# Splitting the S5 loop into scan and output parts, with two buffers per channel tile

### Which function is being tuned?

```python
def _s5_branch(u, A_re, A_im, log_dt, B_re, B_im, C_re, C_im, D_skip, w_glu, b_glu):
    ...
    bu_r = jnp.einsum('gnp,blgp->blgn', B_re.astype(jnp.float32), uf)
    bu_i = jnp.einsum('gnp,blgp->blgn', B_im.astype(jnp.float32), uf)
    b_r = coef_r * bu_r - coef_i * bu_i
    b_i = coef_r * bu_i + coef_i * bu_r
    ...
    _, _, s_r, s_i = lax.associative_scan(_complex_combine, (a_r, a_i, b_r, b_i), axis=1)
    y = (jnp.einsum('gpn,blgn->blgp', C_re.astype(jnp.float32), s_r)
         - jnp.einsum('gpn,blgn->blgp', C_im.astype(jnp.float32), s_i)
         + D_skip.astype(jnp.float32).reshape(SSM_GROUPS, SSM_GROUP) * uf)
    y = jax.nn.gelu(y.reshape(bsz, L, SSM_WIDTH))
    y = y * jax.nn.sigmoid(y @ w_glu.astype(jnp.float32) + b_glu.astype(jnp.float32))
    return y.astype(u.dtype)
```

### Which lines change?

WB, KT, SA and Sbf get a second copy, picked by ct % 2. `s5_main_b` is split into `s5_scan` and `s5_c` (outputs and gelu), and the loop calls the scan of ct, `s5_main_a` of ct + 1, `s5_c` of ct, `s5_prep` of ct + 2. To make room, Ta and Tb move to the place of CNr and CNi, behind a new barrier, Q2 and Q4 go, and G1 and G2 have one buffer each. Lines that only rename a key or a buffer in the same way are left out below.

```diff
@@ -514,17 +514,19 @@
...
-        Ta = [Sb.take([128, TM, 32], F32) for _ in range(2)]
-        Tb = [Sb.take([128, TM, 32], F32) for _ in range(2)]
-        WBr = Sb.take([128, TM, 128], BF16)
-        WBi = Sb.take([128, TM, 128], BF16)
-        KT = Sb.take([128, TM, 128], BF16)
-        SA = [Sb.take([128, 4, 2, NM + 1], F32) for _ in range(2)]
-        Q1, Q2, Q3, Q4 = [Sb.take([128, 4, NM], F32) for _ in range(4)]
-        Sbf = Sb.take([128, 4, 2, NM + 1], BF16)
+        P.barrier()
+        Sal = Region(arena, RD_.start, RD_.start + 8192)
+        Ta = [Sal.take([128, TM, 32], F32) for _ in range(2)]
+        Tb = [Sal.take([128, TM, 32], F32) for _ in range(2)]
+        WBr2 = [Sb.take([128, TM, 128], BF16) for _ in range(2)]
+        WBi2 = [Sb.take([128, TM, 128], BF16) for _ in range(2)]
+        KT2 = [Sb.take([128, TM, 128], BF16) for _ in range(2)]
+        SA = [Sb.take([128, 4, 2, NM + 1], F32) for _ in range(4)]
+        Q1, Q3 = [Sb.take([128, 4, NM], F32) for _ in range(2)]
+        Sbf2 = [Sb.take([128, 4, 2, NM + 1], BF16) for _ in range(2)]
         ysf = Sb.take([128, L], F32)
-        G1 = [Sb.take([128, 512], F32) for _ in range(2)]
-        G2 = [Sb.take([128, 512], F32) for _ in range(2)]
+        G1 = [Sb.take([128, 512], F32) for _ in range(1)] * 2
+        G2 = [Sb.take([128, 512], F32) for _ in range(1)] * 2
...
@@ -557,7 +559,10 @@
...
         def s5_main_a(ct):
             bs_ = 4 * (ct % 2)
-            for ri, (Bt, WB, wk) in enumerate(((BtR, WBr, 'WBr'), (BtI, WBi, 'WBi'))):
+            cb_ = ct % 2
+            WBr, WBi, KT, Sbf = WBr2[cb_], WBi2[cb_], KT2[cb_], Sbf2[cb_]
+            sb_ = 2 * cb_
+            for ri, (Bt, WB, wk) in enumerate(((BtR, WBr, ('WBr', cb_)), (BtI, WBi, ('WBi', cb_)))):
...
@@ -580,27 +585,30 @@
...
             P.act(lambda e: e.activation(out=KT[:, 1:TM, :].rearrange("p a b -> p (a b)"), in_=psY[:, 128:TM * 128], func=AF.Copy),
-                  reads=['ps0', 'ps1', 'ps2', 'ps3'], writes=['KT'])
+                  reads=['ps0', 'ps1', 'ps2', 'ps3'], writes=[('KT', cb_)])
...
             ci_ = 0
-            P.act(lambda e: e.activation(out=SA[0][:, :, :, 1:NM + 1],
+            P.act(lambda e: e.activation(out=SA[sb_][:, :, :, 1:NM + 1],
                                          in_=psS.rearrange("p (a c) -> p a c", a=4)[:, :, 0:2 * NM].rearrange("p a (b c) -> p a b c", b=2), func=AF.Copy),
-                  reads=['ps4', 'ps5', 'ps6', 'ps7'], writes=sa_keys(0))
-        def s5_main_b(ct):
+                  reads=['ps4', 'ps5', 'ps6', 'ps7'], writes=sa_keys(sb_))
+        def s5_scan(ct):
             bs_ = 4 * (ct % 2)
+            cb_ = ct % 2
+            WBr, WBi, KT, Sbf = WBr2[cb_], WBi2[cb_], KT2[cb_], Sbf2[cb_]
+            sb_ = 2 * cb_
             ci_ = 0
             for s_ in range(NS):
                 d = 1 << s_
                 n_ = NM - d
-                cur, nxt = SA[ci_], SA[1 - ci_]
+                cur, nxt = SA[sb_ + ci_], SA[sb_ + 1 - ci_]
                 for sp_ in range(4):
                     st = 4 * ct + sp_
                     mr = MUR[:, s_, st:st + 1]
...
@@ -609,19 +617,24 @@
...
-                P.pool(lambda e, nxt=nxt, cur=cur, d=d: e.tensor_copy(out=nxt[:, :, :, 1:1 + d], in_=cur[:, :, :, 1:1 + d]), reads=sa_keys(ci_), writes=[('SA', 1 - ci_, 'r', 'h'), ('SA', 1 - ci_, 'i', 'h')])
+                          reads=kc_ + ['MUI', ('Q3', sp_)], writes=[('SA', sb_ + 1 - ci_, 'i', sp_)])
+                P.pool(lambda e, nxt=nxt, cur=cur, d=d: e.tensor_copy(out=nxt[:, :, :, 1:1 + d], in_=cur[:, :, :, 1:1 + d]), reads=sa_keys(sb_ + ci_), writes=[('SA', sb_ + 1 - ci_, 'r', 'h'), ('SA', sb_ + 1 - ci_, 'i', 'h')])
                 ci_ = 1 - ci_
-            kfin = sa_keys(ci_)
-            P.act(lambda e, fin=SA[ci_]: e.activation(out=Sbf, in_=fin, func=AF.Copy), reads=kfin, writes=['Sbf'])
+            kfin = sa_keys(sb_ + ci_)
+            P.act(lambda e, fin=SA[sb_ + ci_]: e.activation(out=Sbf, in_=fin, func=AF.Copy), reads=kfin, writes=[('Sbf', cb_)])
+        def s5_c(ct):
+            bs_ = 4 * (ct % 2)
+            cb_ = ct % 2
+            WBr, WBi, KT, Sbf = WBr2[cb_], WBi2[cb_], KT2[cb_], Sbf2[cb_]
+            sb_ = 2 * cb_
...
@@ -645,17 +658,21 @@
...
+                P.act(lambda e, csl=csl, gb=gb: e.activation(out=G1[gb], in_=ysf[:, csl], func=AF.Square), reads=['ysf'], writes=[('G1', 0)])
+                ts_('dve', G1[gb], G1[gb], 0.044715, 1.0, ALU.mult, ALU.add, [('G1', 0)], [('G1', 0)])
+                tt_('dve', G1[gb], G1[gb], ysf[:, csl], ALU.mult, [('G1', 0), 'ysf'], [('G1', 0)])
+                P.act(lambda e, gb=gb: e.activation(out=G2[gb], in_=G1[gb], func=AF.Sigmoid, scale=2.0 * math.sqrt(2.0 / math.pi)), reads=[('G1', 0)], writes=[('G2', 0)])
+                tt_('dve', ygT[:, ct, csl], G2[gb], ysf[:, csl], ALU.mult, [('G2', 0), 'ysf'], [('ygT', ct, c4)])
         s5_prep(0)
+        s5_main_a(0)
+        s5_prep(1)
         for ct in range(4):
-            s5_main_a(ct)
+            s5_scan(ct)
             if ct + 1 < 4:
-                s5_prep(ct + 1)
-            s5_main_b(ct)
+                s5_main_a(ct + 1)
+            s5_c(ct)
+            if ct + 2 < 4:
+                s5_prep(ct + 2)
...
@@ -666,8 +683,8 @@
...
-                P.act(lambda e, oc=oc, pb=pb, gb=gb: e.activation(out=G2[gb], in_=ps[pb], func=AF.Sigmoid, bias=bglu[:, oc:oc + 1]), reads=['ps%d' % pb, 'bglu'], writes=[('G2', gb)])
-                tt_('dve', ysT[:, oc, csl], G2[gb], ygT[:, oc, csl], ALU.mult, [('G2', gb), ('ygT', oc, c4)], [('ysT', oc, c4)])
+                P.act(lambda e, oc=oc, pb=pb, gb=gb: e.activation(out=G2[gb], in_=ps[pb], func=AF.Sigmoid, bias=bglu[:, oc:oc + 1]), reads=['ps%d' % pb, 'bglu'], writes=[('G2', 0)])
+                tt_('dve', ysT[:, oc, csl], G2[gb], ygT[:, oc, csl], ALU.mult, [('G2', 0), ('ygT', oc, c4)], [('ysT', oc, c4)])
...
```

More of the change, by code:

```diff
@@ L582, in s5_main_a @@
             P.act(lambda e: e.activation(out=KT[:, 1:TM, :].rearrange("p a b -> p (a b)"), in_=psY[:, 128:TM * 128], func=AF.Copy),
-                  reads=['ps0', 'ps1', 'ps2', 'ps3'], writes=['KT'])
+                  reads=['ps0', 'ps1', 'ps2', 'ps3'], writes=[('KT', cb_)])
             P.dve(lambda e, ct=ct: e.scalar_tensor_tensor(out=KT[:, 0, :], in0=ident_f, scalar=Dcol[:, ct:ct + 1], in1=psY[:, 0:128], op0=ALU.mult, op1=ALU.add),
-                  reads=['ident_f', 'Dcol', 'ps0'], writes=['KT'])
+                  reads=['ident_f', 'Dcol', 'ps0'], writes=[('KT', cb_)])
             for sp_ in range(4):
-                for ri, (WB, wk) in enumerate(((WBr, 'WBr'), (WBi, 'WBi'))):
+                for ri, (WB, wk) in enumerate(((WBr, ('WBr', cb_)), (WBi, ('WBi', cb_)))):
                     reg = sp_ * 512 + ri * NM
@@ L611, in s5_main_b @@
                     q1, q3 = Q1[:, sp_, :], Q3[:, sp_, :]
-                    kc_ = [('SA', ci_, 'r', sp_), ('SA', ci_, 'i', sp_), ('SA', ci_, 'r', 'h'), ('SA', ci_, 'i', 'h')]
+                    kc_ = [('SA', sb_ + ci_, 'r', sp_), ('SA', sb_ + ci_, 'i', sp_), ('SA', sb_ + ci_, 'r', 'h'), ('SA', sb_ + ci_, 'i', 'h')]
                     P.dve(lambda e, q1=q1, cr=cr, mr=mr, n_=n_, d=d: e.scalar_tensor_tensor(out=q1[:, 0:n_], in0=cr[:, 0:n_], scalar=mr, in1=cr[:, d:NM], op0=ALU.mult, op1=ALU.add),
@@ L615, in s5_main_b @@
                     P.dve(lambda e, q1=q1, ci=ci, nmi=nmi, nr_=nr_, n_=n_, d=d: e.scalar_tensor_tensor(out=nr_[:, d:NM], in0=ci[:, 0:n_], scalar=nmi, in1=q1[:, 0:n_], op0=ALU.mult, op1=ALU.add),
-                          reads=kc_ + ['NMUI', ('Q1', sp_)], writes=[('SA', 1 - ci_, 'r', sp_)])
+                          reads=kc_ + ['NMUI', ('Q1', sp_)], writes=[('SA', sb_ + 1 - ci_, 'r', sp_)])
                     P.dve(lambda e, q3=q3, ci=ci, mr=mr, n_=n_, d=d: e.scalar_tensor_tensor(out=q3[:, 0:n_], in0=ci[:, 0:n_], scalar=mr, in1=ci[:, d:NM], op0=ALU.mult, op1=ALU.add),
@@ L619, in s5_main_b @@
                     P.dve(lambda e, q3=q3, cr=cr, mi=mi, ni_=ni_, n_=n_, d=d: e.scalar_tensor_tensor(out=ni_[:, d:NM], in0=cr[:, 0:n_], scalar=mi, in1=q3[:, 0:n_], op0=ALU.mult, op1=ALU.add),
-                          reads=kc_ + ['MUI', ('Q3', sp_)], writes=[('SA', 1 - ci_, 'i', sp_)])
-                P.pool(lambda e, nxt=nxt, cur=cur, d=d: e.tensor_copy(out=nxt[:, :, :, 1:1 + d], in_=cur[:, :, :, 1:1 + d]), reads=sa_keys(ci_), writes=[('SA', 1 - ci_, 'r', 'h'), ('SA', 1 - ci_, 'i', 'h')])
+                          reads=kc_ + ['MUI', ('Q3', sp_)], writes=[('SA', sb_ + 1 - ci_, 'i', sp_)])
+                P.pool(lambda e, nxt=nxt, cur=cur, d=d: e.tensor_copy(out=nxt[:, :, :, 1:1 + d], in_=cur[:, :, :, 1:1 + d]), reads=sa_keys(sb_ + ci_), writes=[('SA', sb_ + 1 - ci_, 'r', 'h'), ('SA', sb_ + 1 - ci_, 'i', 'h')])
                 ci_ = 1 - ci_
-            kfin = sa_keys(ci_)
-            P.act(lambda e, fin=SA[ci_]: e.activation(out=Sbf, in_=fin, func=AF.Copy), reads=kfin, writes=['Sbf'])
+            kfin = sa_keys(sb_ + ci_)
```

(7 more changed lines are left out.)

### Where does the old version spend its time?

One profiled execution on the slowest core, in us unless ns is written; L12 is line 12 of the kernel. 1 busy time (PEld: TensorE's weight loads), 2 busy tenths in 40 slices (PEclk: granted clock), 3 DMA queues, 4 the chain that ended last, 5 costly groups with the idle time before them and its releaser, 6 DMA issues.

```text
span 2902.0 us, 27675 instructions; the slowest of 8 cores (2863.3 to 2902.0 us)
## 1 busy us (share of the span) xinstructions
PE 1619.1 (56%) x8598; PEld 678.0 (23%) x8598; DVE 1523.3 (52%) x2872; ACT 571.7 (20%) x1025; POOL 485.3 (17%) x577
## 2 busy tenths in 40 slices
PE   5104546484484124161633516416699678899889
PEld 2002223242141001010101102102234233344334
DVE  4187362614244888888999999990033241111111
ACT  4000102010244122131231312202212241101110
POOL 0062313000004030405060160000200002201210
PEclk9555555555696555555555555555599899999999
DMA  5100000000200000000000000000360349944971
GB/s 138 13 0 1 1 1 1 0 1 0 29 1 1 0 0 0 1 0 0 1 1 0 0 0 1 0 0 1 30 58 1 88 88 100 100 66 66 102 85 57
DMA packets 156257, 75.06 MB, mean 26 GB/s; under 512 B 130768, under 2 KB 147664, under 8 KB 156112
## 3 DMA queue, kind: packets, MB, share of 16 engines
q0 software_dynamic: 134752, 46.68, 15.3%
q1 hardware_dynamic: 21360, 26.61, 3.0%
HBM read 111.55 MB, written 8.39 MB: 41 GB/s over the span
## 4 chain that ended last, share of the span: by engine, by line
DVE 42%; PE 36%; DMA 7%; issue 6%; ACT 6%; POOL 1%; DVEq 1%; SPq 1%; ACTq 0%; POOLq 0%
DVE arena L818 22%; PE psall L1057 5%; PE psall L1040 5%; PE psall L1043 5%; PE psall L631 5%; PE psall L590 4%; DMA arena<-w_ffn_gate 3%; DVE arena L413 3%; DVE arena L816 2%; DVE arena L821 2%; DMA arena<-w_in 2%; DVE arena L822 2%; PE psall L942 2%; PE psall L948 2%; DVE arena L615 1%
## 5 line engine op out<-in xcount | busy, mean ns | idle before, releaser
L818 DVE TENSOR_SCALAR_CACHE_REDUCE arena<-arena 128x384 bf16<-128x384 f32 (+13 forms) x434 | 624.8, 1477 | 27.5 <-DVE arena L816 0.5
L866 PE MATMUL psall<-arena 128*128 128x512 bf16 x270 | 164.3, 608 | 359.0 <-DVE arena L838 359.0
L868 ACT ACTIVATE arena<-psall 128x1024 bf16<-128x1024 f32 x136 | 139.2, 1024 | 724.7 <-PE psall L866 723.5
L1046 DVE TENSOR_TENSOR arena<-arena,psall 128x512 bf16<-128x512 f32 x88 | 60.5, 688 | 316.4 <-PE psall L1043 303.1
L1040 PE MATMUL psall<-arena 128*128 128x512 bf16 x704 | 174.6, 393 | 59.5 <-DMA arena<-w_ffn_gate 59.5
L413 DVE TENSOR_TENSOR arena<-arena 128x512 bf16<-128x512 f32 (+6 forms) x239 | 150.2, 651 | 91.6 <-ACT arena L421 52.1
L870 PE MATMUL psall<-arena 128*128 128x65 bf16 x1088 | 81.4, 240 | 185.8 <-ACT arena L868 185.8
L1043 PE MATMUL psall<-arena 128*128 128x512 bf16 x704 | 169.3, 384 | 0.0
L862 PE MATMUL psall<-arena 64*128 64x512 bf16 x272 | 164.4, 605 | 0.0
L1057 PE MATMUL psall<-arena 128*128 128x512 bf16 x704 | 152.3, 379 | 0.0
L413 POOL TENSOR_TENSOR arena<-arena 128x512 f32<-128x512 f32 (+1 forms) x96 | 121.9, 1282 | 165.2 <-PE psall L638 83.9
(11 more groups left out here) (192 smaller groups left out, 2373.6 us busy)
## 6 DMA issues: line engine op xcount, KB each, us to landing
arena<-x SPq DMA_DIRECT2D x32, 512.0 KB, 3.7
arena<-w_ffn_gate POOLq DMA_DIRECT2D x44, 256.0 KB, 4.8
arena<-w_ffn_up POOLq DMA_DIRECT2D x44, 256.0 KB, 5.7
arena<-w_ffn_down POOLq DMA_DIRECT2D x4, 2816.0 KB, 23.6
y<-arena SPq DMA_DIRECT2D x32, 256.0 KB, 2.0
arena<-w_in POOLq DMA_DIRECT2D x16, 256.0 KB, 21.2
arena<-w_in POOLq DMA_DIRECT2D x2, 1024.0 KB, 17.8
arena<-w_out POOLq DMA_DIRECT2D x2, 1024.0 KB, 17.0
```

The costliest lines, as they stand in the source:

```text
L818: P.dve(lambda e, g=g: e.tensor_scalar(out=bias[gp][g][:, 0:Svs[g]], in0=isc[gp][g][:, 0:Svs[g]], scalar1=cand[:, g:g + 1].bitcast(F32), s ...
L866: P.pe(lambda e, half=half, bsrc=bsrc: e.matmul(ps_s[:, half * 512:(half + 1) * 512], lhsT=bsrc, rhs=ident4, start=False, stop=True), read ...
L868: P.act(lambda e, pb=pb: e.activation(out=PT[pb], in_=ps_s, func=AF.Exp, scale=0.125), reads=['ps4', 'ps5'], writes=[('PT', pb)])
```

### What were the times without the change?

| what | value |
|---|---|
| time, median of 2 runs | 2909.66 us (2906.77 to 2912.55) |
| the profiled execution's own time | 2903.57 us |
| its span, slowest core | 2902.0 us (cores: 2863.3 to 2902.0) |
| DVE busy | 1523.3 us, 52% of the span |
| PE busy | 1619.1 us, 56% |
| state-input matmuls (L590) of ct 1 | 369.43 to 396.40 us |
| DVE coefficients of ct 2, under them | 371.70 to 389.51 us |
| scan of ct 1 | 397.61 to 440.2 us |
| output matmuls of ct 1 | 441 to 480 us, granted clock 0.50 |
| next S5 period: L568 to L568 | 364.33, 500.45, 627.01 us |
| last gelu ends, GLU | 753.9, 754.47 to 775 us |

### What was predicted before the run?

The prediction took the S5 stage's four channel tiles to run as one chain with nothing long overlapping. Its terms summed 43 - 11 + 7 = +39 us, so 2948 us, 1.3% slower, range 2928 to 2970.

### What happened to the run time?

Run time went up by 1.8%.

The changed kernel takes 2952.03 us (median of 11 runs), the kernel before 2900.99 us (median of 10 runs). The ratio is 1.0181, with a 95% interval of 1.0143 to 1.0219. The change makes the kernel slower by about 1.8%. The prediction was 2948 us, 1.3% slower; it started from 2909.66 us, the median of the two runs known then.

The account below looks back on a forecast made before the run.

Parts of the forecast that it names:

- No long overlap is gained: S5 stage: in-order queues keep the next tile's 27 us of state-input matmuls starting only after the scan.
- DVE's coefficients, bank clearing and copy, +43 us: S5 tiles: DVE coefficients newly on the path, about 20 us each for tiles 2 and 3; clearing less copy 1 us a tile.
- GpSimd had 21 operations left, 29 us: S5 coefficients: GpSimd's 21 remaining operations at 1.39 us take 29 us, mostly hidden by roughly 20 us of gelu.
- The barrier gives 11 us back: Before the first S5 scan: DVE reaches tile 0's coefficients about 14 us earlier, the first scan starts only 11 us earlier.
- tile 1's coefficients would be contended: S5 after the barrier: contention on tile 1's coefficients leaves the first scan only 11 us earlier.
- The GLU, +7 us, because one G2 buffer makes sigmoid and product take turns: GLU: sigmoid and product alternate at about 1.6 us, sixteen times, against sigmoids every 0.69 + 0.35 us before: +7 us.
- A higher granted clock in the 70 us of back-to-back matmuls: S5 matmuls, counter-case: clock above 0.50 shortens them by up to a third in three tiles, about 2882 us; faster by over 2%: 0.03.

### Why was the prediction right?

The main cause of the slowdown is the place of the DVE coefficient operations. In the new order the coefficients of tiles 2 and 3 stand in DVE's queue between the gelu of one tile and the scan of the next, on the chain that sets the end. Before, they ran under the state-input matmuls, which now come before the outputs of the tile ahead, while DVE is idle (0.35 us busy in the 32 us of tile 1's). From one scan copy to the next the two tiles concerned became 21.6 and 22.4 us longer. With the old call order put back and all buffers of the change kept, the kernel took 2899.88 us, ratio 1.0007 to the kernel before. With only those DVE operations left out for tiles 2 and 3 (which then use the matrices of tiles 0 and 1), it took 2908.82 us, ratio 1.0038.

Point by point:

- **No long overlap is gained: right.** The prediction said that ScalarE's queue has the copy of the finished scan ahead of the next tile's WB evictions, so that the next state-input matmuls can't start under the scan. With that one copy moved behind the evictions the kernel took 2848.71 us, ratio 0.9812 to the kernel before, and the matmuls ran under the scan; each of three tiles became 33 us shorter than in the changed kernel. The Trainium skill, "PSUM — Partial Sum Buffer", section "Engine vs sequencer instructions", states that ScalarE's, VectorE's and GpSimd's queues are strictly first in, first out; the trace agrees, with ScalarE idle for 50.01 us ahead of the copy at 296.06 although the next tile's WB matmuls, whose results it evicts next, had been over since 255.
- **DVE's coefficients, bank clearing and copy, +43 us: right in kind, a little small.** The three tiles measured 21.6 + 22.4 + 1.8 = 45.8 us. The coefficients of tile 2 take 20.3 us (392.2 to 412.5), those of tile 3 21.1 us (550.2 to 571.3), where the prediction had about 20 us each. It reckoned that GpSimd had 21 operations left, 29 us; there were 19, and they took 26.9 us (369.4 to 396.4).
- **The barrier gives 11 us back: right in sign, too large.** It measured 6.8 us in the changed kernel, and 7.7 us with the barrier alone. The small DVE operations did fall back to 0.17 us, and DVE reached tile 0's coefficients 12.5 us earlier (180.96 against 193.45). But GpSimd's 48 operations then took 73.5 us (176.6 to 250.1), 1.53 us each, where they had taken 66.7 us, 1.39 us each, in the kernel before, with only small DVE operations beside the first third of them. The prediction said that tile 1's coefficients would be contended, without working out how long. So tile 1's coefficients on DVE ran beside GpSimd nearly to their end, and took 33.3 us (220.2 to 253.5), and the first scan, whose input was ready at 246.0, had to wait for them. This is the term that was mis-sized most, by 4 us.
- **The GLU, +7 us, because one G2 buffer makes sigmoid and product take turns: right.** It measured 6.4 us, a sigmoid every 1.58 us. With two buffers each of G1 and G2 again it is gone: the GLU took 18.7 instead of 25.7 us (one execution).
- **A higher granted clock in the 70 us of back-to-back matmuls: didn't come.** The granted clock stayed at 0.50 (1.2 GHz) from 297 to 369 us, with TensorE busy for 70 of the 72 us. That the matmuls would have shortened by up to a third with a higher clock is shown by no run.

The landmarks of the stage add up to 45.5 us of the 47.9 us between the two profiled executions, where the prediction had 39: the barrier gave 4 us less than predicted, and the coefficients and what goes with them cost 3 us more. The medians differ by 51 us, and the interval of the ratio reaches from about 41 to 64 us in time, so what lies between 45.5 and 51 isn't told apart from the scatter of the runs. It wasn't tried further. That the predicted time of 2948 us lies only 4 us from the measured 2952.03 us is luck: the sum was 12 us too small, and the two runs that it was added to had a median 8.7 us above the 2900.99 us measured later.

### What carries over to other kernels?

Second buffers allow an overlap, but in kernels where each engine works off its queue in program order, the order of recording decides. For each engine, write down its queue across one loop turn and look for an operation that waits for the long step and stands ahead of work that should run under it. Here it was one 1 us copy on ScalarE, and it decided between 2952 and 2849 us, between 1.8% slower and 1.9% faster than the kernel before. Then look at what the new order takes out of its old shadow: 24 DVE operations that had cost nothing under the matmuls cost 20 to 21 us a tile between a gelu and a scan.

### What did the runs show of the hardware that was not expected?

- VectorE and GpSimd slow each other when both run elementwise operations with two inputs in SBUF. A 128x512 tensor_tensor takes 0.72 us on DVE alone (14.46/20, in the kernel before) and 1.46 us beside GpSimd (35.09/24); GpSimd's takes 1.27 us where DVE is mostly idle (six in 7.62 us, right behind the outputs) and 1.53 us beside a busy DVE (22.95/15). The Trainium skill, "SBUF — State Buffer", section "Who interferes with whom", states that a DVE instruction with two SBUF inputs contends with a GpSimd instruction that reads SBUF. The trace agrees, though one operation of each took about 1.5 us together and not 0.72 + 1.27 = 1.99 us, so they don't wholly take turns.
- DVE operations with one input are slowed as well. The gelu's 128x512 tensor_scalar in the kernel after, first beside GpSimd's coefficients, then alone:

```profile
537.07 1.37 DVE L419 TENSOR_SCALAR arena<-arena 128x512 f32<-128x512 f32 x1
...
690.73 0.43 DVE L419 TENSOR_SCALAR arena<-arena 128x512 f32<-128x512 f32 x1
```

So the gelu of tile 1, from its first square to its last sigmoid, takes 16.7 us beside GpSimd and that of tile 2 11.0 us without it, in a place that is on the chain in either order.

- That has a use: with the barrier alone put into the kernel before, which holds GpSimd's work back, the S5 stage was 7.7 us shorter (one execution, read by its lengths), because a chain of 16-wide DVE operations (a tensor_scalar 0.17 us alone, 1.05 us beside GpSimd) was on the chain that sets the end and GpSimd's work wasn't.
- The same small weight can land some 18 us apart on the cores of one execution. In the one with the barrier alone ScalarE's first step behind the load of b_glu starts at 119 to 125 us from the start of the span on cores 2 to 5 and at 135 to 141 us on the other four. So positions of two profiled executions can be compared only from a landmark of the stage itself.
